# One run of two-tile steps for banded and latent attention

**Trace summary.** The page is one execution under the profiler, slowest core; times in us unless marked ns, Lnnn a source line. Parts: engine busy times, 40 slices in busy tenths (PEclk is TensorE's granted clock), DMA queues, the critical chain, the costliest instruction groups (busy, mean ns, idle before and its releaser), DMA issues.

```text
span 3231.8 us, 44838 instructions
## 1 busy us (share of the span) xinstructions
PE 3073.6 (95%) x14188; PEld 2426.3 (75%) x14188; DVE 1299.0 (40%) x2259; ACT 729.8 (23%) x1486; POOL 2184.9 (68%) x3028
## 2 busy tenths in 40 slices
PE   5999999999989999999997879999999999999998
PEld 4667888888767688888885657778887776778886
DVE  4554343222465533534245454432224554442223
ACT  4422111010343111211023343310002333320101
POOL 5456778787864577888783326677878444777875
PEclk8999999999999999999998899999999999999999
DMA  4112223222321122222221102222222112222222
GB/s 155 65 67 79 98 98 105 97 98 98 122 80 66 66 98 96 97 98 98 98 101 51 56 33 82 85 92 98 98 98 98 55 58 69 95 79 98 96 98 87
DMA packets 77772, 282.88 MB, mean 88 GB/s; under 512 B 8624, under 2 KB 9136, under 8 KB 76848
## 3 DMA queue, kind: packets, MB, share of 16 engines
q1 hardware_dynamic: 74160, 267.31, 24.0%
q10 hardware_dynamic: 3456, 13.50, 1.2%
HBM read 278.68 MB, written 2.10 MB: 87 GB/s over the span
## 4 chain that ended last, share of the span: by engine, by line
PE 87%; DVE 7%; ACT 2%; issue 2%; DMA 0%; DVEq 0%; ACTq 0%; SPq 0%
PE pa L595 43%; PE pd L595 37%; PE pd L762 2%; PE po L787 1%; PE pa L624 1%; ACT work L186 1%; DVE pair L190 1%; PE pa L770 1%; DVE work L194 1%; DVE work L210 1%; DVE qk L190 1%; DVE t L190 1%; PE pd L806 1%; PE pd L658 1%; DVE work L190 0%
## 5 line engine op out<-in xcount | busy, mean ns | idle before, releaser
L551 POOL TENSOR_TENSOR w_lo<-w_raw,w_hi 128x256 fp32r<-128x256 f32 x2016 | 1561.6, 805 | 42.0
L546 POOL TENSOR_SCALAR w_hi<-w_raw 128x512 fp32r<-128x512 f32 x1008 | 625.1, 639 | 976.8 <-PE pa L595 597.6
L595 PE MATMUL pa<-h_hi,w_hi 128*128 128x512 f32 x1888 | 760.6, 403 | 21.8 <-issue 20.5
L595 PE MATMUL pa<-h_lo,w_hi 128*128 128x512 f32 x1888 | 743.8, 394 | 0.0
L595 PE MATMUL pa<-h_hi,w_lo 128*128 128x512 f32 x1888 | 743.6, 394 | 0.0
L595 PEld LDWEIGHTS pa<-h_hi,w_hi 128*128 128x128 f32 x1888 | 360.2, 191 | 124.6 <-issue 48.1
L595 PEld LDWEIGHTS pa<-h_lo,w_hi 128*128 128x128 f32 x1888 | 360.0, 191 | 77.6 <-issue 4.9
L595 PEld LDWEIGHTS pa<-h_hi,w_lo 128*128 128x128 f32 x1888 | 359.2, 190 | 77.2
L595 PE MATMUL pd<-b_hi,w_hi 128*128 128x512 f32 x1024 | 400.7, 391 | 5.7 <-DVE po L190 2.5
L595 PE MATMUL pd<-b_hi,w_lo 128*128 128x512 f32 x1024 | 398.7, 389 | 0.0
L595 PE MATMUL pd<-b_lo,w_hi 128*128 128x512 f32 x1024 | 398.7, 389 | 0.0
(11 more groups left out here) (169 smaller groups left out, 3235.2 us busy)
## 6 DMA issues: line engine op xcount, KB each, us to landing
w_raw<-in_w SPq DMA_DIRECT2D x504, 512.0 KB, 3.2
mrg<-in_mem ACTq DMA_DIRECT2D x4, 1024.0 KB, 4.9
mrg<-in_nabias ACTq DMA_DIRECT2D x2, 2048.0 KB, 8.3
x_res<-in_x SPq DMA_DIRECT2D x8, 256.0 KB, 5.4
out_y<-mrg ACTq DMA_DIRECT2D x8, 256.0 KB, 2.1
vbuf<-in_count ACTq DMA_DIRECT2D x2, 512.0 KB, 4.1
b_all<-in_delta ACTq DMA_DIRECT2D x2, 448.0 KB, 4.1
rope<-in_rope SPq DMA_DIRECT2D x1, 512.0 KB, 10.4
```

The lines of the kernel that those rows point to most:

```text
L546: ins = nc.gpsimd.tensor_scalar(w_hi[:, j, half], raw[:, j % RR, half], 1.0, 1.0, ALU.mult, ALU.mult)
L551: ins = nc.gpsimd.tensor_tensor(w_lo[:, j, part], raw[:, j % RR, part], w_hi[:, j, part].bitcast(F32), ALU.subtract)
L595: ins = mm(out, a, b, start=(first and k == 0 and e == 0), stop=(last and k == k_n - 1 and e == 2))
```

**Old kernel.**

- median of 3 runs: 3235.96 us (3231.57 to 3242.11)
- profiled execution, its own time: 3233.59 us
- its span in the profile: 3231.8 us
- TensorE busy: 3073.6 us (95%)
- GpSimd busy: 2184.9 us (68%)
- VectorE busy: 1299.0 us (40%)
- ScalarE busy: 729.8 us (23%)
- granted TensorE clock, mean: 0.98
- DMA, mean: 88 GB/s

**Computes.**

```python
def even_mixer(h, positions, w_in, sinks, q_norm, w_uq, kv_norm, w_ukv, w_out):
    z = h @ w_in                                  # 512 x (512 + 128 + 128 + 384 + 256 + 32)
    qa, ka, va, cq, ckv, kr = jnp.split(z, EVEN_SPLITS, axis=-1)
    qa = rope(qa.reshape(b, s, SWA_HEADS, HEAD_DIM), positions)
    ka = rope(ka.reshape(b, s, SWA_KV_HEADS, HEAD_DIM), positions)
    oa, _ = banded_attention(qa, ka, va, SWA_WINDOW - 1, sink=sinks)
    qb = (rms_norm_2(cq, q_norm) @ w_uq).reshape(b, s, MLA_HEADS, 64 + 32)
    q_nope, q_rope = jnp.split(qb, [64], axis=-1)
    kvb = (rms_norm_2(ckv, kv_norm) @ w_ukv).reshape(b, s, MLA_HEADS, 64 + 64)
    k_nope, vb = jnp.split(kvb, [64], axis=-1)
    k_rope = rope(kr[:, :, None, :], positions)[:, :, 0]
    ob = causal_mla_attention(q_nope, rope(q_rope, positions), k_nope, k_rope, vb)
    return jnp.concatenate([oa, ob], axis=-1) @ w_out
...
x = x + mixers[layer](rms_norm_2(x, mix_norms[layer]))
x = x + memory_cross_attention(rms_norm_2(x, xn), rms_norm_2(mem, mn), wq, wkv, wo)
x = x + swiglu(rms_norm_2(x, fn), wg, wu, wd)
```

**Change tried.** The banded and the latent attention become one run of 34 steps (`second`), with a list of what stands beside each. Keys and values of the banded attention, and its mask, move to buffers of their own; the latent attention's queries and keys use the other half of their ring. The squares and norms of the latents are split in two (queries, values). The half of the output product that takes the banded heads is done in eight pieces "A" of half size beside latent steps, straight into x; the other half is done behind the run by the routine that the cross attention already had. The order of the weight chunks follows, three chunks of padding fall away, and half rows of the output weights are loaded two to a chunk.

```diff
+SECOND = [0, 1, 2, 3, 6, 7, 8, 4, 9, 10, 5, 11, 12, 13, 14, (20, 0), 15, (22, 0), 16, (24, 0), (26, 0),
+          (20, 1), (22, 1), (24, 1), (26, 1)]
+NLOADED = NCHUNK - 2 * (24 + 5 * KT - len(FRONT)) - 3
...
-        return 2 * (p % 2) + j if self.kind == "mla" else p % 2
+        return 2 * ((p + 1) % 2) + j if self.kind == "mla" else p % 2
     def k_slot(self, p, j):
         if self.kind == "mla":
-            return 2 * (p % 2) + j
-        if self.kind == "swa":
-            return 0
+            return 2 * ((p + 1) % 2) + j
         if self.kind == "na":
             return 2 + p % 2
         return p if self.kind in ("mem", "cross") else p % 2
@@ -264,7 +267,7 @@
         if self.kind == "dil":
             a = (p % 2) * 512 + kt * P + HD * j
         elif self.kind == "swa":
-            a = kt * P + HD * j
+            return vbuf[:, kt * P + HD * j:kt * P + HD * j + HD]
...
+def second(swa, mla):
+    beside = [
+        [(swa, 1, "Cq")],
+        [(LAT, 0, "L"), (swa, 1, "Rq")],
+        [(LAT, 1, "L")],
+        [(LAT, 2, "L")],
+        [(swa, 2, "Cq")],
+        [(LAT, 3, "L"), (swa, 2, "Rq")],
+        [(LAT, 0, "Q"), (LAT, 4, "L")],
+        [(swa, 3, "Cq")],
+        [(LAT, 0, "Kr"), (swa, 3, "Rq")],
+        [(LAT, 0, "V"), (LAT, 0, "Rr")],
+        [(LAT, 0, "NQ")],
+        [(LAT, 0, "NV")],
+        [(LAT, 0, "U")],
+        [(mla, 0, "Cm")],
+        [(mla, 0, "Rq"), (mla, 0, "Rq2")],
+        [(mla, 1, "Cm")],
+        [(mla, 1, "Rq"), (mla, 1, "Rq2")],
+        [],
+        [(LAT, 0, "Lm"), (LAT, 0, "A")],
+        [(LAT, 1, "A")],
+        [(mla, 2, "Cm")],
+        [(mla, 2, "Rq"), (mla, 2, "Rq2"), (LAT, 2, "A")],
+        [(LAT, 3, "A")],
+        [],
+        [(mla, 3, "Cm")],
+        [(mla, 3, "Rq"), (mla, 3, "Rq2"), (LAT, 4, "A")],
+        [(LAT, 5, "A")],
+        [],
+        [(LAT, 6, "A")],
+        [(LAT, 0, "M")],
+        [(LAT, 7, "A")],
+        [], [], [],
+    ]
+    return one_run((swa, mla), beside)
...
+        band, band_keys, band_values = mrg[:, 5, 0:2 * P], mrg[:, 6], mrg[:, 7]
+        latent_root = (vbuf[:, 0:S], vbuf[:, S:2 * S])
...
+            def load_halves(at, row, half):
+                sp.wait_ge(wsplit, at - RR + 1)
+                part = dram["w"][row:row + 2, :, 512 * half:512 * half + 512].rearrange("a p n -> p a n")
+                sp.dma_start(raw[:, at % RR].rearrange("p (a n) -> p a n", a=2), part).then_inc(loaded[at % RR], 16)
...
+                elif what == "Kr":
+                    linear(bank_a()).then_inc(cdone, 1)
+                    note_qs()
+                elif what == "Rr":
+                    rot(swap96)
+                elif what in ("Q", "V"):
+                    square_sum(3 if what == "Q" else 2, ones)
+                elif what in ("NQ", "NV"):
+                    for _ in range(3 if what == "NQ" else 2):
+                        n.take("t_full")
+                        n.take("split_full")
+                    n.latents = n.last("split_full")
+                elif what == "U":
+                    pe.wait_ge(split_full, n.latents)
+                    s = next_chunk()
+                    for i in range(ST):
+                        bank = bank_a()
+                        ins = products(bank[:, :], [(h_hi[:, 3 + k, P * i:P * i + P], h_lo[:, 3 + k, P * i:P * i + P])
+                                                    for k in range(2)], [w_tile(s, k, 512) for k in range(2)])
+                        if i < ST - 1:
+                            n.take("pa_full")
+                            ins.then_inc(pa_full, 1)
+                        else:
+                            ins.then_inc(cdone, 1)
+                elif what == "A":
+                    if p % 2 == 0:
+                        n.half_slot = next_chunk()
+                    if p == 0:
+                        pe.wait_ge(*n.banded)
+                    ins = linear(bank_a(), B, 4, 0, slot=n.half_slot, w_0=4 * (p % 2))
+                    ins.then_inc(*((cdone, 1) if p % 2 else (half_full, 1)))
...
-                                pe.wait_ge(kcopy, n.last("kcopy"))
+                                pe.wait_ge(kcopy, 2 * p + 2)
+                                pe.wait_ge(kr_full, 1)
...
-            attend(Phase("swa", 4, 0), after=LATENTS.prepare(0))
-            linear(bank_a()).then_inc(cdone, 1)
-            note_qs()
-            rot(swap96)
-            square_sum(3, ones)
-            square_sum(2, ones)
-            for m in range(5):
-                n.take("split_full")
-                n.take("t_full")
-            wait_splits()
-            s = next_chunk()
-            for i in range(ST):
-                bank = bank_a()
-                ins = products(bank[:, :], [(h_hi[:, 3 + k, P * i:P * i + P], h_lo[:, 3 + k, P * i:P * i + P]) for k in range(2)],
-                               [w_tile(s, k, 512) for k in range(2)])
-                if i < ST - 1:
-                    n.take("pa_full")
-                    ins.then_inc(pa_full, 1)
-                else:
-                    ins.then_inc(cdone, 1)
-            pe.wait_ge(kr_full, 1)
-            attend(Phase("mla", 4, 4), after=MEMORY.prepare(0))
-            pad(3)
-            residual(B, prepare=True)
-            def cross_and_ffn(last=False):
-                stream_norm()
-                memory(Phase("cross", 4, 4))
-                attend(Phase("cross", 4, 4))
+            swa, mla = Phase("swa", 4, 0), Phase("mla", 4, 4)
+            piece(swa, 0, "Cq")
+            piece(swa, 0, "Rq")
+            run(second(swa, mla))
+            def half_residual():
                 split = n.last("split_full")
                 pe.wait_ge(split_full, split - 1)
                 for c in range(4):
@@ -1010,6 +1083,13 @@
                         else:
                             ins.then_inc(cdone, 1)
                         prepared()
+            half_residual()
+            def cross_and_ffn(last=False):
+                stream_norm()
+                memory(Phase("cross", 4, 4))
+                attend(Phase("cross", 4, 4))
+                half_residual()
...
+                elif what in ("Q", "V"):
+                    first, k_n = (0, 3) if what == "Q" else (3, 2)
+                    for m in range(first, first + k_n):
+                        wait_read(act, n, n.latents[m])
+                        square(crope[:, m])
+                    root(latent_root[what == "V"], k_n * P, S, k_n)
+                elif what in ("NQ", "NV"):
+                    for m in range(3) if what == "NQ" else range(3, 5):
+                        hi_t(h_hi[:, m])
...
+                elif what == "Rr":
+                    roped(kbuf[HD:96, 0], slice(HD, 96), 2).then_inc(qk_full, 1)
+                    dve.wait_ge(qk_full, n.last("qk_full"))
+                    for k in range(1, 4):
+                        ins = v.tensor_copy(kbuf[HD:96, k], kbuf[HD:96, 0])
+                        if k < 3:
+                            chain(ins)
+                    ins.then_inc(kr_full, 1)
+                elif what in ("Q", "V"):
+                    note_a()
+                elif what in ("NQ", "NV"):
+                    wait_root()
+                    tiles, r = (range(3), latent_root[0]) if what == "NQ" else (range(3, 5), latent_root[1])
+                    for k in tiles:
+                        gain = col("b0_qn", k) if k < 3 else col("b0_kvn", k - 3)
+                        lo_t(k, to_t(lambda o: scaled(o, crope[:, k], gain, r)), (h_lo, h_hi))
+                elif what == "U":
+                    n.take("cdone")
+                    note_a(4)
+                elif what == "A":
+                    i = n.take("pa_done")
+                    if p % 2:
+                        n.take("cdone")
+                        dve.wait_ge(cdone, n.last("cdone"))
+                    else:
+                        dve.wait_ge(half_full, p // 2 + 1)
+                    v.tensor_tensor(x[:, p], x[:, p], pa[i % RA][:, :], ALU.add).release(pa_done, i)
```

More of the change, by code:

```diff
@@ L82 @@
 LAYER = chunk_counts()[0]
-NLOADED = NCHUNK - 2 * (24 + 5 * KT - len(FRONT))
+SECOND = [0, 1, 2, 3, 6, 7, 8, 4, 9, 10, 5, 11, 12, 13, 14, (20, 0), 15, (22, 0), 16, (24, 0), (26, 0),
+          (20, 1), (22, 1), (24, 1), (26, 1)]
+NLOADED = NCHUNK - 2 * (24 + 5 * KT - len(FRONT)) - 3
 CREDIT = {"pd_done": RD, "sq_used": 2, "acc_part": 2, "qk_full": 2, "e_full": 0, "pv_done": 2}
@@ L282, in pieces @@
     def pieces(self):
[L284 to L292, removed]
+        return {"dil": ("Cq", "Ck", "Rq", "Cv", "Rk", "Tv"), "cross": ()}[self.kind]
+RET, LAT = Phase("ret", 2, 0), Phase("latents", 1, 0)
 def memory_steps(tiles):
@@ L329, in front, with one_run @@
     ]
-    tiles = [(ph, p, a) for ph in (mem, na) for p in range(ph.pairs) for a in range(len(ph.tiles))]
+    return one_run((mem, na), beside)
+def second(swa, mla):
[34 more added lines that the diff above has]
+    return one_run((swa, mla), beside)
+def one_run(phases, beside):
```

(131 more changed lines are left out.)

**After the run.** The kernel needs nearly the same time, 0.22% less.

The changed kernel took 3228.3 us (median of 20 executions, 3222.28 to 3236.08) against 3235.9 us before (20 executions): a ratio of 0.9978, 95% interval 0.9971 to 0.9984. It is faster by about 7.6 us, where 42 were forecast. The profiled execution of after is its fastest, 3222.28 us. It came to its first banded scores 5.1 us earlier than that of before (1712.8 against 1717.9 us), through work that the change does not touch.

What follows compares the result with a forecast made beforehand. TensorE bounds the kernel, but in the changed stretch latency is what is waited for. Gains of 23 and 25 us, 48 together, less some 6 given back, gave 3194 us, 42 below before; range 3174 to 3214 us.

Steps and rivals of the forecast that it cites:

- 4 us on square sums and rotation: First 18 steps of the merged run: about 4 us added to 121 us for square sums and rotation.
- some 6 us on late norms: Given back from the 48 us: some 6 for late norms, VectorE's extra additions and steps with a clock below 1.00.
- the old stretch: From 1715 to 1956 us: TensorE no bound, latency waited for; the 41 us with only the latents worked on were removed.
- a full piece beside a softmax step: Step with a full piece 7.8 us, without 4.64; the piece costs 3.2 us there instead of 5.4.
- the sum of 125 us against 148: First 18 steps: 12 x 7.8 + 6 x 4.6 = 121 us, plus about 4, against 107 + 41 = 148.
- the gain of 23: Gain in us forecast for the first 18 steps, 125 us against 148.
- A half piece beside a step: Latent steps: a step with a half piece priced at 5.8 us, an estimate between 4.6 and 7.8.
- a bare step: Attention step without a dense piece: 4.64 us each, from three latent steps before, used as 4.6.
- The gain of 25: The 16 latent steps: 90 us against 93 + 22 = 115, a gain of 25 us.
- the half of the output product that stays: The output product's half not moved beside latent steps was to cost what it did.
- The way named for a slower kernel: Latents' roots and norms queue ahead of softmax; 34 steps stretched by 1.7 us give about 3246 us; slower, chance 0.03.

**Why the prediction was wrong.**

The main cause of the small gain is the norms of the latents. With their squares, square sums, roots, scaling and splitting left out, the changed kernel took 3200.8 us instead of 3228.3: they cost 27.5 us inside the merged run, more than three times what the change gained. The forecast had put 4 us on square sums and rotation, and some 6 us on late norms, VectorE's extra additions and a lower clock together. The square sums' own passes are about 5 of the 27.5 us; the rest is waiting, and the lower clock behind the waits.

- Right: TensorE was not the bound in the old stretch, and a full piece beside a softmax step costs little. The forecast priced such a step at 7.8 us; the first six steps of the changed kernel, each with a full piece, took 7.7 us on average (46.5 us from the scores at 1712.81 to those at 1759.29 us).
- Wrong, the step "about 4 us for square sums and rotation", and with it the sum of 125 us against 148 and the gain of 23. The stretch from the first banded to the first latent scores took 148.5 us against 147.3 before, so it gained nothing in the trace. The norms had their own stretch of 41 us; merging moved their chain of engines taking turns between softmax steps and did not hide it. TensorE stood in its own order in front of two square sums (5.48 and 4.66 us). With the first put behind the full piece of its own step, and the second behind that of the step before, the kernel took 3219.1 us, 9.2 less. It stood 6.22 us for a copy that ScalarE's program has behind its roundings, and 5.71 us for the last low part. Leaving out only scaling and splitting gave 12.9 us by the medians and 9.4 us by the traces.
- Why nothing covered it: scaling overwrites the tiles of the normed stream that the projections read, so all of these must come first. The two steps with scaling beside them have no dense work, and over the four steps from the second square sum to the product of the latents (41 us) TensorE is busy for 21.1 us at a clock of 0.71.
- Wrong too, where the sum was divided: its first part counted 18 steps, but the 148 us it was set against run to the first latent scores, and these come in step 17, behind 16 banded steps. This leaves the total as it was and moves two steps, 9 us. Like against like, the forecast had 116 us (112 plus 4) for the first 16 steps, which took 148.5, and 99 us for the last 18, which took 103.4. So it is luck that the first stretch took 121.2 us without the norms, where the sum had 121. The 5 us above 116 that are left without the norms lie mainly in steps 14 to 16, beside which stand the projections and rotation of the first latent heads: they took 26.4 us there against 20 by the forecast's prices. What in them costs more was not tested.
- The latent part was nearly right. A half piece beside a step was forecast at 1.2 us more than a bare step, and measured at 1.25 (10.0 us for eight, by the run with the half pieces undone). Its 103.4 us are 4 above the 99, and one step alone, that of the memory's square sum, took 10.6 us where a bare step was priced at 4.6. The gain of 25 forecast for this part was 13.0 in the trace, 9 of the 12 us by the division of the steps.
- Wrong, that the half of the output product that stays costs what it did: it took 27.1 us, 5.2 more than half of 43.7. VectorE and ScalarE need 3.2 us a tile against 2.7 us of passes, and TensorE stands 2.04 us before the next product. Another 1.7 us went before the next norm, where eight passes ran at the lower clock soon behind this gap. With the half pieces undone the kernel took 3232.0 us, so they are worth about 3.7 us net by the medians (with overlapping intervals) and 5.4 us by the traces, not 25.
- The account by the traces: -1.2 + 13.0 - 5.2 - 1.7 = 4.9 us gained in the stretch. The medians say 7.6; the 2.7 us between them are within the spread of the executions (14 us) and are not explained.
- The way named for a slower kernel was that roots and norms in the in-order queues of ScalarE and VectorE stand ahead of the softmax of their step, and stretch all 34 steps by 1.7 us. The wait of 6.22 us was of this kind. The square sums were the reverse: ScalarE's squares stood behind the exponentials, and TensorE waited. And the loss lay in four steps (scores at 1759.29, 1793.32, 1808.54 and 1819.43 us), stretched by 6 to 11 us each over the forecast's prices, and not in 34.

The Trainium skill, "Trainium Architecture — The Big Picture", section "Inside one NeuronCore", says that each engine has its own instruction stream and that they meet only at semaphores. The trace agrees: dense passes stood behind a wait of 5.48 us in TensorE's own stream, and when they were put ahead of it, the wait was gone.

**What to carry to other kernels.**

A serial chain that crosses engines (square, sum, root, scale, round, low part) did not get cheap here by standing beside other work; price it as its own latency per tile, and ask which pieces that are free of it can stand in front of each of its waits. In an in-order queue a wait goes behind the dense work of its step: moving two entries of a list gave 9.2 us here, about as much again as the whole change (7.6 us). When a stage is priced by steps, take its length from a row of the stage as a whole, with the odd steps and the drain, and count the steps between the same two marks before and after; when work is moved ahead ask whether what stays is still long enough to hide the other engines' work.

**What the runs showed of the hardware.**

The loss from a wait was larger than the wait. After the wait of 5.48 us six records of a square sum took 5.12 us, at a granted clock of 0.50, the lower of its two levels, over most of them; without the wait, 2.99 us at 1.00. A full piece after the wait of 5.71 us took 7.30 us, against 5.66 to 5.71 us in steps without such a wait. The granted clock over the four steps from the second square sum to the product of the latents was 0.71 with the norms, 0.79 without. A gap of 2.04 us behind the half product was followed by eight passes at the lower level in one profiled execution, and by none in another. The Trainium skill, "TensorE: Matmul & The Clock Gate", section "What's actually happening", says that the clock is either 1.2 or 2.4 GHz and that activity releases it to the higher level. The trace agrees: the granted clock was 0.50 over the records behind the wait and 1.00 over the same records behind dense passes.
